# One-hot groups of the second tile by ScalarE and VectorE in turn, with fewer half rows ahead of the last eight groups

### Which function is being tuned?

```python
def expert_block(args):
    hh, ii, gg = args                       # 128 tokens, their experts, their gates
    act = jnp.einsum('tkd,td->tk', peer_u[ii], hh)
    w = gg * jax.nn.gelu(act)
    return jnp.einsum('tk,tkd->td', w, peer_v[ii])
out = lax.map(expert_block, (hb, ib, gb)).reshape(b, s_len, dm)
return x + out
```

### Which lines change?

ScalarE fills the even groups of the second tile and VectorE makes the odd ones, up to the last eight, which remain VectorE's; before, ScalarE had three of four. `hot_time` is set anew for them. One half row instead of four is added ahead of the last eight groups, and one behind each odd one of these but the last, instead of one behind each of the eight. The first half rows use the buffers in another order, the waits for them with it, and `V_FIRST` (first half rows that are all of the first tile) falls from 12 to 4.

```diff
@@ on_act
     if q < NWG:
         return q % 4 != 3
-    return q < 2 * NWG - QT // GT and q % 4 != 3
+    return q < 2 * NWG - QT // GT and q % 2 == 0
@@ hot_time
     if q < NWG + 16:
-        return SLOTS + 81 + (q - NWG) * 5 // 4
-    return SLOTS + 108 + (q - NWG - 16) * 9 // 4
+        return SLOTS + 82 + (q - NWG) * 11 // 8
+    return SLOTS + 112 + (q - NWG - 16) * 7 // 4
@@
-V_FIRST = 12
+V_FIRST = 4
@@ build
-        vgath = [late[:, 32768 + HALF * k:32768 + HALF * (k + 1)] for k in range(NVG)]
+        vgath = [late[:, 32768 + HALF * k:32768 + HALF * (k + 1)] for k in (4, 5, 0, 1, 2, 3)]
@@ gpsimd
-                    last = max(m for m in range(TT * SLOTS) if ROW_SLOT[m] == NG + n // 2)
+                    last = max(m for m in range(TT * SLOTS) if ROW_SLOT[m] == NG + (n // 2 + 2) % 3)
                     pool.wait_ge(dotted, direct(last + 1))
@@ vector
             dve.wait_ge(weighted, 3)
-            for n in range(2):
-                add_gathered(n)
             weigh(1, 2)
-            for n in range(2, 4):
-                add_gathered(n)
+            add_gathered(0)
             for q in range(2 * NWG - QT // GT, 2 * NWG):
                 make_hot(q)
-                add_gathered(q - 2 * NWG + V_FIRST)
+                if q % 2 and q < 2 * NWG - 1:
+                    add_gathered((q - 2 * NWG + QT // GT) // 2 + 1)
```

### What does the profiler show before the change?

One profiled execution on the slowest core, in us unless ns is written; L12 is line 12 of the kernel. 1 busy time (PEld: TensorE's weight loads), 2 busy tenths in 40 slices (PEclk: granted clock), 3 DMA queues, 4 the chain that ended last, 5 costly groups with the idle time before them and its releaser, 6 DMA issues.

```text
span 2113.1 us, 20611 instructions
## 1 busy us (share of the span) xinstructions
PE 1738.2 (82%) x7557; PEld 1404.9 (66%) x7557; DVE 1475.2 (70%) x2011; ACT 773.1 (37%) x1410; POOL 731.8 (35%) x528
## 2 busy tenths in 40 slices
PE   6999999999999997998888843342435999999991
PEld 5888877888888886887877743332324666666660
DVE  5556354554566645589999989998797566666668
ACT  5444445556554545200332228895751000000000
POOL 0000000000000000055666687777475444444455
PEclk9999999999999999999999975555555999999995
DMA  7555434645656554399999999999697999999999
GB/s 252 192 187 179 142 138 155 226 167 199 199 206 210 182 190 161 109 409 404 380 421 421 420 421 422 421 405 423 264 413 243 410 409 409 409 409 409 409 405 347
DMA packets 183637, 643.24 MB, mean 304 GB/s; under 512 B 21091, under 2 KB 21747, under 8 KB 149875
## 3 DMA queue, kind: packets, MB, share of 16 engines
q0 software_dynamic: 74944, 408.45, 47.8%
q1 hardware_dynamic: 108418, 233.42, 30.8%
q10 hardware_dynamic: 176, 0.07, 0.0%
HBM read 639.80 MB, written 2.10 MB: 304 GB/s over the span
## 4 chain that ended last, share of the span: by engine, by line
PE 43%; DMA 23%; DVE 19%; POOL 6%; ACT 5%; issue 3%; DVEq 0%; ACTq 0%; POOLq 0%
PE ps L1434 35%; DMA late<-in_peer_v,rope 19%; DVE late L1306 9%; POOL late L441 6%; DMA late<-in_peer_u,mask 3%; PE ps L1654 3%; DVE resid L1389 3%; ACT att L853 1%; PE ps L1716 1%; PE ps L1693 1%; PE ps L1469 1%; ACT stage L853 1%; DMA late<-in_peer_u,expert_idx 1%; DVE stage L1356 1%; ACT att L860 1%
## 5 line engine op out<-in xcount | busy, mean ns | idle before, releaser
L1434 PE MATMUL ps<-weight_parts,rowsT_parts 128*128 128x512 f32 x3264 | 757.4, 392 | 1.4 <-DVE rowsT_parts L1169 1.4
L1434 PEld LDWEIGHTS ps<-weight_parts,rowsT_parts 128*128 128x128 f32 x3264 | 612.3, 189 | 129.7 <-issue 1.8
L909 DVE TENSOR_TENSOR weight_parts<-weight_ring,weight_parts 128x1024 fp32r<-128x1024 f32 x272 | 331.1, 1224 | 335.9 <-ACT weight_parts L489 334.4
L1740 PE MATMUL ps<-normed,late 128*128 128x512 f32 x1024 | 442.0, 595 | 0.7 <-ACT late L828 0.7
L489 ACT ACTIVATE weight_parts<-weight_ring 128x1024 fp32r<-128x1024 f32 x272 | 286.9, 1060 | 370.0 <-PE ps L1434 369.5
L1740 PEld LDWEIGHTS ps<-normed,late 128*128 128x128 f32 x1024 | 302.5, 296 | 139.7 <-issue 2.7
L1306 DVE CUSTOM_DVE_ANT_0 late<-late,normed 128x2048 f32<-128x2048 f32 x159 | 357.5, 2287 | 9.6 <-DMA late<-in_peer_u,expert_idx 4.4
L441 POOL DMA_INDIRECT late<-in_peer_v,rope x256 | 260.9, 1019 | 263.3 <-DVE resid L1389 240.3
L441 POOL DMA_INDIRECT late<-in_peer_u,expert_idx x128 | 212.6, 1661 | 228.7 <-DVEq L1246 105.0
L441 POOL DMA_INDIRECT late<-in_peer_u,mask x128 | 250.9, 1960 | 92.8 <-DVE tri L1306 51.5
L1389 DVE SCALAR_TENSOR_TENSOR resid<-late,tri,resid 128x1024 f32<-128x1024 f32 x128 | 164.4, 1284 | 89.2 <-DMA late<-in_peer_v,rope 89.2
(11 more groups left out here) (238 smaller groups left out, 1282.5 us busy)
## 6 DMA issues: line engine op xcount, KB each, us to landing
weight_ring<-in_w_in SPq DMA_DIRECT2D x88, 1024.0 KB, 4.9
normed<-in_peer_v SPq DMA_DIRECT2D x128, 512.0 KB, 6.8
weight_ring<-in_w_out SPq DMA_DIRECT2D x16, 1024.0 KB, 5.1
weight_ring<-in_w_peer_q SPq DMA_DIRECT2D x13, 1024.0 KB, 5.7
weight_ring<-in_w_mkv SPq DMA_DIRECT2D x8, 1024.0 KB, 4.9
weight_ring<-in_w_fox_up SPq DMA_DIRECT2D x8, 1024.0 KB, 5.0
weight_ring<-in_w_ret_up SPq DMA_DIRECT2D x8, 1024.0 KB, 5.0
weight_ring<-in_w_mq SPq DMA_DIRECT2D x4, 1024.0 KB, 5.3
```

The costliest lines, as they stand in the source:

```text
L909: V.tensor_tensor(ws[:, 1, n % NRING], raw[:, n // 2 % NRING, n % 2 * KU:(n % 2 + 1) * KU], ws_hi[:, n % NRING], ALU.subtract).then_inc(lo ...
L1434: ins = T.matmul(ps[:, 2 * par + t, :], hTs[:, rp, k0 + KU * i + kk, t * P:(t + 1) * P], ws[:, wp, n % NRING, kk, :], start=i == 0 and kk ...
L1740: ins = T.matmul(ps[:, 2 * t + b, :], wide0[:, i // 64, :, i % 64] if t == 0 else wide1[:, :, i], vdense[i % NVD][:, b * CW:(b + 1) * CW], ...
```

### How long did it take before?

| | before |
|---|---|
| median of three runs | 2113.23 us (2111.76 to 2118.49) |
| the profiled execution | 2114.84 us, its span 2113.1 us |
| DVE busy | 1475.2 us, 70% |
| ACT busy | 773.1 us, 37% |
| PE busy | 1738.2 us, 82% |
| POOL busy | 731.8 us, 35% |
| moved by DMA | 643.24 MB |
| half-row additions, L1389 | 256, 1284 ns of one |
| dot products of the second tile by rows and `normed`, L1306 | 2287 ns of one |

### Faster or slower?

Run time went down by 0.71%.

The changed kernel takes 2101.25 us (median of five runs, 2097.83 to 2103.66), the kernel before 2116.79 us over its five. The ratio is 0.9929, with a 95% interval of 0.9913 to 0.9945: by that ratio 15.0 us less (11.6 to 18.4). The profiled execution took 2102.01 us, its span is 2099.9 us.

What follows compares the result with a forecast made beforehand. VectorE's waits for ScalarE's groups were taken to stop the transfers; the dense product would begin 10 + 7.6 + 5.6 = 23 us earlier, less 9.5 us for postponed half rows, some 13 us: 2100 us, range 2093 to 2108.

Steps and rivals of the forecast that it cites:

- The dots end 10 us earlier: Second tile's dot products: 18.4 us of VectorE's waits go, six more groups cost 9.8, row waits some 2.
- ScalarE's pace: Second tile: fill 4.8, spreading 2.1 and store 0.6 take 7.4 us for two groups, so four take 14.8, not 17.9.
- VectorE's own: Second tile: VectorE's schedule is about 7.7 us for two groups, so its waits for the spreading should go.
- The dense product begins 23 us earlier: Start of the dense product, before at 1625.9: earlier by 10 + 7.6 + 5.6 us.
- begin 5 us behind the dots instead of 12.6: Last eight groups: only one half row comes first instead of four, so they begin sooner; the 7.6 us term.
- about 17: Last eight groups: with three half rows between them they take about 17 us instead of 22.6; the 5.6 us term.
- Seven half rows are made up at the end for 9.5 us: Behind the dense product: about seven postponed half rows at 394 GB/s or less, about 1.35 us each.
- The sum: Whole kernel: 23 us earlier start less 9.5 us given back, some 13 us, so 2100 us.
- The feared other side: VectorE waits for a late spreading in each pair, postponed adds cost 1.4 us each: 2120 us; chance of slower 0.03.

### Why was the prediction right, and where its sizes were off?

**The main cause.** VectorE had stood still for 18.4 us, in four waits of 2.9 to 5.2 us, because it asked for a buffer of one-hot pairs before ScalarE had come that far; the gathers of rows, which VectorE frees, stopped with it. With only the turns of ScalarE and VectorE and the new row numbers, and the half rows left as they were, the kernel took 2102.8 us, ratio 0.9944 to the kernel before: 11.8 us less, where the whole change has 15.0. What had to go was the wait and not ScalarE's share: with ScalarE at three groups of four again, and VectorE's groups made at later rows, the changed kernel took 2093.6 us, ratio 0.9904, while the same with the old row numbers took 2110.5 us, ratio 0.9972. Their medians are 17 us apart (14 by the two ratios). Apart from the row numbers, the two kernels differ only in the weights of the tile's second part, which are made one group of rows later in the faster one; that was not tried by itself.

**The dots end 10 us earlier.** The prediction took 18.4 us of waits, less 9.8 us for six more groups on VectorE, plus 2 us of waits for rows. In the two profiles the last dot product ends 9.8 us earlier, and 11.6 us earlier counted from the making of the second tile's first weights, as the stage of the change began 1.8 us later there. ScalarE's pace, predicted as 7.4 us for two groups (its three terms add up to 7.5), is 7.5. VectorE's own, predicted as about 7.7, is 7.6, so the waits are gone by a narrow margin. The price of the turns is visible too: VectorE without a gap for 50 us, and the transfers down to 75% in one stretch of ten. ScalarE at three of four with late row numbers, where VectorE has the six groups less, ended the dots 6.5 us sooner still.

**The dense product begins 23 us earlier.** It began 24.5 us earlier in the profiles. The last eight groups were said to begin 5 us behind the dots instead of 12.6, and begin 2.7 us behind them, so this term is 9.9 us and not 7.6. Of the 12.6, 7.2 us had been three waits for half rows that had not landed (4.7, 1.7 and 0.8 us), of which the prediction named the first. The eight groups take 16.7 us, as said (about 17), but they had taken 21.4 and not 22.6: the 22.6 counted the half row behind the last group, which the dense product did not wait for. That term is 4.8 us and not 5.6.

**Seven half rows are made up at the end for 9.5 us.** This is the term that was mis-sized. The count was right: 35 stand behind the dense product instead of 28. But each took 1.66 us and not 1.35, so 11.6 us went back. The prediction took the rate of ten microseconds from the middle of that stretch, 394 GB/s; the whole stretch ran at 345 GB/s in the kernel before and runs at 338 now, with stops of 0.2 to 1.6 us before additions that wait for the next half row. The longest of them, in VectorE's timeline of the changed kernel:

```profile
2068.64 1.28 DVE L1389 SCALAR_TENSOR_TENSOR resid<-late,head_v,resid 128x1024 f32<-128x1024 f32 x1 [1.56 <-DMA late<-in_peer_v,rope]
```

With only the new order of half rows and buffers, and ScalarE's share and the row numbers as before, 11.5 us came back likewise (45.3 to 56.8 us), and 14.6 us of earlier start left 3.4 us in the profile; the times say 5.9 us, with 3.2 to 8.5 in the interval.

**The sum.** 23 less 9.5 was 13.5, said as 13. In the profiles it is 24.5 and 0.4 (the dense product a little shorter), less 11.6, or 13.2, with a stage that began 1.8 us late; without that it is 15.0, as the ratio of the times says. The terms that were off lie on opposite sides (2.3 us too little for the start of the last groups; 0.8 us too much for their length and 2.1 us too little for what is given back), so in part it is luck that the total came so near. So is the nearness of 2100 to the measured 2101.25 us: the kernel before stood at 2113.23 us when the forecast was made and at 2116.79 over its five runs, so 15 us off the later median come out beside 13 us off the earlier one. In the profiles the two halves of the change add up, counted from the same point: 11.6 us by the turns and row numbers alone and 3.4 us by the order alone, 15.0 together. By the times they are 11.8 and 5.9 us, with some microseconds of spread. The feared other side, VectorE waiting again in each pair, did not come: the turns leave no wait for TensorE at all.

**What the order behind the dots is worth.** The gain there is the waiting that ended, and not the additions that moved. Put behind the last groups, a half row lets the dense product begin 1.2 us sooner and costs about 1.6 us at the end. By this estimate the seven moved cost some 3 us net (11.6 - 8.4), and the 7.2 us of waits paid for it. With the three half rows between the groups put off as well, the dense product began 3.7 us sooner, 39 were left behind it instead of 35, and the time stayed, at 2101.6 us: in the ten microseconds around the start of the dense product the transfers were down to 5%, as no addition freed a buffer.

It stays open how much of the 3 to 6 us won by the order behind the dots belongs to the new order of the buffers, by which the first gather can start one row earlier; that was not tried by itself.

### What carries over to other kernels?

Where two engines feed one chain in a fixed order and one of them also carries the bottleneck's stream, look at the place in that stream where it joins the chain before you shift work: a wait there stops the stream. Moving the join to a later row cost nothing here, while giving that engine more of the chain did (the dots ended 6.5 us later). Cost a start that comes earlier together with what it puts off: count the work that is left behind the long stage, and price it by the mean of that stretch, stops and the last landing included, not by its best part.

### What did the runs show of the hardware?

At the start of the dense product one issue of a gather by GpSimd takes 6.52 us, where the three after it take 0.94 each. From the timeline of the changed kernel:

```profile
1600.05 6.52 POOL L441 DMA_INDIRECT late<-in_peer_v,rope  x1 [3.31 <-DVE resid L1389]
...
1606.88 0.94 POOL L441 DMA_INDIRECT late<-in_peer_v,rope  x1 [0.30 <-issue]
```

VectorE is then in a burst of additions of half rows without a gap, each 1.20 us behind the last. The last four of them begin during this issue, the last is done at 1605.8, and the issue ends at 1606.6. The transfers stand still: from 1601 to 1606 their share is 0.00. All six kernels show this issue with 6.52 us, and in each it ends 0.8 us behind the last addition of the burst. The six are not independent, though: each time the issue is released by the first addition of the burst, with the same five buffers left for VectorE to add.

In the Trainium skill, "SBUF — State Buffer", section "Who interferes with whom", a VectorE instruction with two SBUF inputs contends with a GpSimd instruction that reads SBUF, and the one that comes second blocks until the first is done. The trace agrees in that the issue ends just behind the burst, yet it stood still through several instructions and not one. That the port is the cause, and that the issue of a gather is an instruction of that kind, are inferences; no run here took the burst apart.

The spreading of a group by TensorE (eight products of 128 x 128) took 2.08 us at a granted clock of 0.50, the lower level (1.2 GHz). For the last eight groups of the kernel before the clock stayed there, the spreadings 2.82 us apart. In the changed kernel two of them lie in each 4.45 us, and the third to the seventh took 1.16 us each; the granted clock is 0.59 in the stretch from 1580 and 0.92 in that from 1590, so mostly the upper level (2.4 GHz). It gave back nothing: TensorE waited 0.5 to 1.7 us for VectorE's pairs before each of these five, and the eighth spreading, for which the dense product waits, took 2.08 us again.
